# Convolution tap and attention-sum copies placed on ScalarE in a hybrid decoder layer

**Profile.** The page is one execution under the profiler, slowest core; times in us unless marked ns, Lnnn a source line. Parts: engine busy times, 40 slices in busy tenths (PEclk is TensorE's granted clock), DMA queues, the critical chain, the costliest instruction groups (busy, mean ns, idle before and its releaser), DMA issues.

```text
span 428.5 us, 7936 instructions
## 1 busy us (share of the span) xinstructions
PE 396.3 (92%) x3082; PEld 309.0 (72%) x3082; DVE 257.3 (60%) x555; ACT 182.0 (42%) x348; POOL 192.7 (45%) x133
## 2 busy tenths in 40 slices
PE   7799999999999999999899999998778999997586
PEld 6499766878777776667566677887666778995365
DVE  2735234999995588788877676699921252351312
ACT  5654247534532442357325733583605143352010
POOL 3547422590874445444545655393963404024020
PEclk9999999999999998999999999999969999998869
DMA  8645131131153221111111030020144200000102
GB/s 262 203 136 148 50 98 50 45 100 52 50 149 98 68 81 50 50 49 49 51 50 50 1 97 13 38 82 18 50 124 176 101 5 3 0 2 24 43 32 99
DMA packets 17205, 30.53 MB, mean 71 GB/s; under 512 B 3416, under 2 KB 3856, under 8 KB 17168
## 3 DMA queue, kind: packets, MB, share of 16 engines
q1 hardware_dynamic: 17168, 30.02, 22.7%
HBM read 27.92 MB, written 2.10 MB: 70 GB/s over the span
## 4 chain that ended last, share of the span: by engine, by line
PE 70%; DVE 18%; issue 4%; ACT 3%; POOL 2%; DMA 1%; SPq 0%; DVEq 0%; ACTq 0%; POOLq 0%
PE bank L627 42%; PE bank L590 5%; PE bank L726 4%; PE bank L742 4%; PE bank L646 4%; DVE arena L1283 2%; DVE arena L1223 2%; PE bank L709 2%; DVE arena L1347 2%; POOL rstd L1438 1%; PE bank L841 1%; PE bank L786 1%; DMA arena<-in_x 1%; PE bank L821 1%; DVE arena L1192 1%
## 5 line engine op out<-in xcount | busy, mean ns | idle before, releaser
L1432 POOL TENSOR_TENSOR w_lo<-w_raw,w_hi 128x1024 fp32r<-128x1024 f32 (+1 forms) x45 | 108.4, 2414 | 89.4 <-ACT w_hi L899 88.7
L904 ACT ACTIVATE arena<-bank 128x512 f32<-128x512 f32 (+5 forms) x83 | 42.9, 528 | 85.4 <-PE bank L590 20.9
L627 PE MATMUL bank<-w_hi,in_hi 128*128 128x512 f32 x176 | 72.5, 412 | 1.5 <-ACT w_hi L899 1.2
L627 PE MATMUL bank<-w_hi,in_lo 128*128 128x512 f32 x176 | 69.2, 393 | 0.0
L627 PE MATMUL bank<-w_lo,in_hi 128*128 128x512 f32 x176 | 69.2, 393 | 0.0
L627 PE MATMUL bank<-in_hi,w_hi 128*128 128x512 f32 (+2 forms) x168 | 66.3, 394 | 1.5 <-DVE in_lo L1132 1.0
L627 PE MATMUL bank<-in_hi,w_lo 128*128 128x512 f32 (+2 forms) x168 | 64.3, 383 | 0.0
L627 PE MATMUL bank<-in_lo,w_hi 128*128 128x512 f32 (+2 forms) x168 | 64.2, 382 | 0.1
L1518 POOL TENSOR_SCALAR arena<-arena,small 128x128 f32<-128x128 f32 (+3 forms) x32 | 35.1, 1104 | 62.8 <-DVE small L1266 62.5
L899 ACT ACTIVATE w_hi<-w_raw 128x1024 fp32r<-128x1024 f32 (+1 forms) x45 | 46.9, 1047 | 26.9 <-PE bank L627 20.4
L995 ACT ACTIVATE arena<-arena,small 128x128 f32<-128x128 f32 (+3 forms) x32 | 20.9, 654 | 59.5 <-DVE small L1241 59.4
(11 more groups left out here) (176 smaller groups left out, 588.9 us busy)
## 6 DMA issues: line engine op xcount, KB each, us to landing
w_raw<-in_w_in SPq DMA_DIRECT2D x36, 512.0 KB, 3.6
arena<-in_x SPq DMA_DIRECT2D x8, 512.0 KB, 5.4
w_raw<-in_w_out SPq DMA_DIRECT2D x8, 512.0 KB, 3.7
out<-arena SPq DMA_DIRECT2D x8, 256.0 KB, 2.0
w_raw<-in_w_in SPq DMA_DIRECT2D x1, 288.0 KB, 6.6
consts<-constants SPq DMA_DIRECT2D x1, 144.0 KB, 3.9
gate<-constants SPq DMA_DIRECT2D x1, 80.0 KB, 6.0
dnw<-in_dn_norm_w SPq DMA_DIRECT2D x1, 64.0 KB, 5.4
```

Source lines behind the costliest of these rows:

```text
L627: ins = nc.tensor.matmul(dst, a, b, start=(k == k_tiles(name)[0] and m == 0), stop=(k == k_tiles(name)[-1] and m == 2))
L904: nc.scalar.activation(dst, at_bank(key)[:, :] if src is None else src, func, **kw).then_inc(free(key), 1)
L1432: nc.gpsimd.tensor_tensor(w_lo[:, u % SPLIT_RING, 0:n], w_raw[:, u % RAW_RING, 0:n], w_hi[:, u % SPLIT_RING, 0:n].bitcast(F32), ALU.subtra ...
```

**Timings so far.**

| what | value |
|---|---|
| median of 3 runs | 431.62 us (431.05 to 431.95) |
| the profiled execution | 430.24 us, its span 428.5 us |
| TensorE busy | 396.3 us, 92% |
| VectorE busy | 257.3 us, 60% |
| ScalarE busy | 182.0 us, 42% |
| GpSimd busy | 192.7 us, 45% |
| mean granted TensorE clock | 0.971 |
| TensorE, VectorE, ScalarE busy in 140 to 285 us | 142.5, 109.2, 69.1 us |
| granted clock in 165 to 180 us | 0.89 |
| first tap on VectorE (L1281) | 12 instructions, 0.48 to 0.78 us |
| the other taps (L1283) | 36 instructions, 43.0 us, median 0.75 us |

**Reference program.**

```python
hn = rms_norm(h, ln_w)
proj = hn @ w_in                       # aq ak av ag | iq ik iw | dq dk dv dz | db da
o_a = dsa_sparse_attention(rms_norm(aq), rms_norm(ak), av, iq, layer_norm(ik), iw) * silu(ag)

def causal_depthwise_conv(x, w):       # w: [4 taps, channels]
    return lax.conv_general_dilated(x, w[:, None, :], window_strides=(1,),
        padding=[(3, 0)], dimension_numbers=("NWC", "WIO", "NWC"),
        feature_group_count=x.shape[-1])

qkv = silu(causal_depthwise_conv(concat([dq, dk, dv]), dn_conv_w))
o_d = chunk_gated_delta_rule(l2_norm(q), l2_norm(k), v, sigmoid(db), g(da))
o_d = rms_norm(o_d, dn_norm_w) * silu(dz)
h = h + concat([o_a, o_d]) @ w_out
```

**Patch.** ScalarE writes the last tap (the unshifted one, i = 3) of each of the twelve convolution tiles into `conv_out`: after the four evictions of a group it multiplies its own copies in `conv_in` by the tap. VectorE adds the other three taps onto that; its plain multiply by tap 0 is gone, and it waits for `tapped` where it waited for the eviction. The copy of the attention sums out of bank 7 goes from VectorE to ScalarE, at the same place of the plan.

```diff
--- before.py
+++ after.py
@@ -453,7 +453,7 @@
             sem(n) for n in ("nmx_ready", "exp_done", "r_ready", "prob_normed", "av_done"))
         q_scale_ready = sem("q_scale_ready")
         mix_hi_ready, mix_lo_ready = sem("mix_hi_ready"), sem("mix_lo_ready")
-        conv_done, conv_silu = sem("conv_done"), sem("conv_silu")
+        conv_done, conv_silu, tapped = sem("conv_done"), sem("conv_silu"), sem("tapped")
         k_squared, k_summed, q_summed = sem("k_squared"), sem("k_summed"), sem("q_summed")
         decay_ready, eps_q_ready, bk_ready = sem("decay_ready"), sem("eps_q_ready"), sem("bk_ready")
         intra_done, intra_masked, qe_done = sem("intra_done"), sem("intra_masked"), sem("qe_done")
@@ -953,6 +953,13 @@
                             if n:
                                 act.wait_ge(conv_done, 4 * (n - 1) + j + 1)
                             copy_out(key, conv_in[:, j, 3:])
+                    if name in ("dk", "dq", "dv"):
+                        n = ("dk", "dq", "dv").index(name)
+                        for j in range(4):
+                            tap = R_CONV + 12 * (TAPS - 1) + ("dq", "dk", "dv").index(name) * 4 + j
+                            wait_out(act, (name, j))
+                            nc.scalar.activation(conv_out[:, 4 * n + j, :], conv_in[:, j, 3:], ACT.Copy,
+                                                 scale=cols[:, tap:tap + 1]).then_inc(tapped, 1)
                 elif kind == "miscT":
                     copy_out(s, misc[:, :, :].rearrange("p t n -> p (t n)"), src=at_bank(s)[:, 0:NT * MISC])
                 elif kind == "gates":
@@ -1001,6 +1008,11 @@
                         if i >= 2:
                             wait_av(act, i - 2)
                         copy_out(s, probT[:, i % 2, 0:n], src=at_bank(s)[:, 0:n])
+                elif kind == "omix":
+                    qb = a[0]
+                    wait_full(act, ("O", qb))
+                    nc.scalar.activation(gate[:, 0:4, qb * P:(qb + 1) * P], heads(bank[7][:, :]), ACT.Copy).then_inc(
+                        free(("O", qb)), 1)
                 elif kind == "silu":
                     n = ("dk", "dq", "dv").index(a[0])
                     for j in range(4):
@@ -1248,11 +1260,6 @@
                             wait_av(dve, i - 2)
                         wait_full(dve, s)
                         nc.vector.tensor_copy(probT[:, i % 2, 0:n], at_bank(s)[:, 0:n]).then_inc(free(s), 1)
-                elif kind == "omix":
-                    qb = a[0]
-                    wait_full(dve, ("O", qb))
-                    nc.vector.tensor_copy(gate[:, :, qb * P:(qb + 1) * P], heads(bank[7][:, :])).then_inc(
-                        free(("O", qb)), 1)
                 elif kind == "gated":
 
                     j = a[0]
@@ -1267,7 +1274,7 @@
                 elif kind == "conv":
                     name, j = a
                     n = ("dk", "dq", "dv").index(name)
-                    wait_out(dve, (name, j))
+                    dve.wait_ge(tapped, 4 * n + j + 1)
                     if n == 0 and j == 0:
                         dve.wait_ge(pool_const, 3)
                     y = conv_out[:, 4 * n + j, :]
@@ -1278,10 +1285,9 @@
                         c = R_CONV + 12 * i + tile
                         return cols[:, c:c + 1]
 
-                    link(nc.vector.tensor_scalar(y, conv_in[:, j, 0:SEQ], tap(0), None, ALU.mult))
-                    for i in range(1, TAPS):
+                    for i in range(TAPS - 1):
                         ins = nc.vector.scalar_tensor_tensor(y, conv_in[:, j, i:i + SEQ], tap(i), y, ALU.mult, ALU.add)
-                        if i < TAPS - 1:
+                        if i < TAPS - 2:
                             link(ins)
                     ins.then_inc(conv_done, 1)
                 elif kind == "dQ":
```

**Predicted.** TensorE was taken as the limit from 140 to 285 us. The terms +1.3 - 0.4 + 0.6 + 0.3 - 1.2 - 0.3 gave +0.3 us, and 431.8 us was predicted, range 429.3 to 433.8 us.

**Outcome.** The kernel now needs 1.0% more time.

The changed kernel takes 435.14 us (434.34 to 436.03, 5 runs) against 431.05 us (429.20 to 431.95, 5 runs): the ratio is 1.0102, with a 95% interval of 1.0069 to 1.0135. It is slower by 4.1 us, outside the range that was given. The profiled execution took 434.34 us, with a span of 432.6 us.

What follows compares the result with a forecast made beforehand.

Steps and rivals of the forecast that it cites:

- 2.2 us of idle TensorE time: Three ScalarE bursts of four tap copies ahead of attention: TensorE waits 1.3 us more after dk, 0.6 dq, 0.3 dv.
- TensorE is the limit and at most 2.5 us of its idle time could be gained: From 140 to 285 us: TensorE busy 142.5 of 145 us, so at most about 2.5 us of idle time can go.
- The burst behind the dk evictions delays an exponential, and behind it the reciprocal, top-k and convolution: Exponential at 149.76 us starts 1.9 us later; less 0.6 us saved, TensorE's wait near 157 us grows by 1.3 us.
- The second convolution gives back 0.4 us: After the first convolution at 154.52 us, the second was to return 0.4 us of the dk burst's cost.
- The dq burst holds up the product of probabilities and values by 0.6 us: Probability copy at 188.77 us slips 1.3 to 1.8 us and holds up the product at 190.09 us by about 0.6 us.
- the dv burst costs 0.3 us: The four tap copies behind the dv evictions on ScalarE were to cost perhaps 0.3 us.
- The sums' bank is freed at once by an idle ScalarE, 1.2 us back: Copy of attention sums, moved to ScalarE, was to run at once and take 1.2 us off TensorE's waits.
- 0.3 us of small waits: Besides the sums' bank, small waits of TensorE were to go, a gain of 0.3 us.
- The clock as a tail of the forecast: Longer gaps near 150 to 158 us lengthen the clock drop at 165 to 180 us: 433.5 us; chance of slower 0.36.

**Why the prediction was wrong.**

The forecast was 431.8 us, a slowdown of 0.2 us from 431.62 us, within 429.3 to 433.8 us. The kernel took 435.14 us. The main cause is the three bursts of four tap copies, placed on ScalarE directly ahead of the attention steps' exponentials and copies. With the whole change kept and the same twelve copies laid one per projection unit, the kernel took 430.86 us, 4.3 us less, and stood level with the kernel before (ratio 1.0008). The amount of ScalarE's work is therefore not the cause.

The forecast saw the bursts, and nearly their price: 2.2 us of idle TensorE time, of which 2.7 us came. The steps that failed are what stood against them and what was left out. It took 1.5 us off, because an idle ScalarE would free the sums' bank at once and small waits would go; nothing came back. And its sum held nothing for a longer time at the low clock, which took 1.7 us.

The stretch from the start of the first dq unit to the start of the last ag unit, with most of the attention in it, adds up in eight kernels. Stretch, idle time and clock are those of the one profiled execution, whose time is given beside the median. The lost clock is the sum over 2 us windows of length times one minus the granted clock; the last column is the stretch less both.

| kernel | median us | profiled us | stretch | TensorE idle | clock lost | rest |
|---|---|---|---|---|---|---|
| before | 431.05 | 430.24 | 122.9 | 2.35 | 1.7 | 118.9 |
| whole change | 435.14 | 434.34 | 126.8 | 4.71 | 3.4 | 118.7 |
| only the sums' copy moved | 436.23 | 436.23 | 127.8 | 4.32 | 5.1 | 118.4 |
| only the taps moved, in bursts | 434.64 | 437.67 | 128.0 | 4.50 | 5.1 | 118.4 |
| whole change, taps spread | 430.86 | 432.09 | 123.5 | 1.57 | 3.4 | 118.5 |
| before, with the bursts as extra work | 440.91 | 443.32 | 133.6 | 6.82 | 8.5 | 118.3 |
| only the taps moved, spread | 429.11 | 430.16 | 119.2 | 0.50 | 0 | 118.7 |
| only the sums' copy moved, ahead of the exponential | 430.12 | 428.62 | 120.1 | 1.28 | 0 | 118.8 |

So in the profiled executions the whole change lost 2.4 us in idle TensorE time and 1.7 us in clock, and 3.9 us in the stretch. Point by point:

- **TensorE is the limit and at most 2.5 us of its idle time could be gained: right.** VectorE dropped 10.7 us of work, and the stretch grew. It is no bound on the time, though: where both the idle time and the clock drop went (taps moved and spread, sums' copy on VectorE), the stretch was 3.8 us shorter than before.
- **The burst behind the dk evictions delays an exponential, and behind it the reciprocal, top-k and convolution: right in mechanism, size somewhat over.** The wait grew from 0.46 to 1.36 us, 0.9 us where 1.3 was forecast. The tap copies took 0.71 us each but started 0.61 us apart, as the price of 0.6 us had it.
- **The second convolution gives back 0.4 us: right in size, its cause not shown.** The waits of 0.24 and 0.19 us are gone. They were gone too where the bursts came as extra work and VectorE kept all four taps.
- **The dq burst holds up the product of probabilities and values by 0.6 us, and the dv burst costs 0.3 us: another wait in both, the first size near by luck, the second mis-sized.** They cost 0.76 and 1.00 us. I followed the product of probabilities and values, which needs the copied data. The wait came at the score product, which needs a PSUM bank that the delayed copy had not yet emptied.
- **The sums' bank is freed at once by an idle ScalarE, 1.2 us back, and 0.3 us of small waits: wrong, and the largest miss among the waits.** ScalarE was idle, but inside its order: the next instruction was an exponential that waited for VectorE, and the sums' copy stood behind it. The waits on this copy were 1.46 us before and 1.59 us after. With the sums' copy alone moved the kernel took 436.2 us; with it moved and put ahead of the exponential, 430.1 us. The Trainium skill's page "Perfetto Trace Analysis", section "Tensor Engine Instruction (MATMUL, LD_WEIGHTS)", calls ScalarE, VectorE and GpSimd strict FIFO, which means that each runs its instructions in the order given. The trace agrees: with the sums' copy alone moved, the copy at 213.03 us started when the exponential of 212.32 us was done, after 2.70 us of idle ScalarE ahead of both.
- **The clock as a tail of the forecast: right in kind, wrongly weighed.** A longer time at the low clock was named as the way to 433.5 us. In the profiled executions it cost 1.7 us more than before, as much as that way assumed, and the sum held nothing for it. TensorE ran at 0.78 and then 0.50 of the full clock from 160 us on, after 1.36 us of idle time. The Trainium skill, page "TensorE: Matmul & The Clock Gate", section "Part 1: The HAM clock gate (the "warmup" mystery)", lists two states of this clock, 1.2 and 2.4 GHz. The trace agrees, with 0.50 in the windows that lie wholly in a drop and 1.00 outside.

The parts of the change do not add. Alone, the burst taps cost 4.4 us and the sums' copy 6.0 us over the kernel before as it ran beside them (430.25 us); together they cost 4.1 us. By the table the stretch grew by 4.9 and 5.1 us with either part alone and by 3.9 us with both; of the 6.1 us between, idle time is 1.8 us and the clock 5.1 us (the last column goes the other way). On the idle time: the waits for the sums' copy were 1.34 and 1.88 us where VectorE kept its full convolution, and 0.82 and 0.58 us in the whole change, whose shorter convolution lets the exponential ahead of the copy start sooner. They were 0.81 and 0.57 us with the taps spread, so the bursts are not needed for that. With the bursts in place, putting the sums' copy back on VectorE gained nothing measurable (ratio 1.0098 against 1.0102). Without them it was worth about 1.75 us (429.11 against 430.86 us), a difference at the edge of the intervals.

What stays open is why the clock drops in one place and not in another. The kernel before dropped at 168 us after waits of 0.46, 0.24 and 0.19 us; with the sums' copy moved ahead of the exponential, waits of 0.46, 0.26 and 0.19 us in the same places were followed by no drop. Nor is it fixed for one kernel: over 19 executions of the kernel before, the mean granted clock of a launch went from 0.964 (433.41 us) to 0.980 (428.84 to 429.44 us). So the clock column holds for its execution alone. The medians of that mean were 0.975 in these 19, 0.968 in the five of the whole change and 0.970 in the ten with its taps spread. How much of the 4.1 us and of the 4.3 us is clock is thus not settled; the idle time, 2.4 us lost by the whole change and 3.1 us regained by spreading its taps, is.

**What to carry to other kernels.**

Work moved to a less busy engine is paid at its place in that engine's order: find what stands right behind it, and what stands right ahead of it and waits. Split it into pieces and lay them where the engine idles under long TensorE work, and put a copy that frees a bank ahead of instructions that wait for others. Where TensorE is the limit, count its idle gaps and the granted clock, not the busy time taken off the other engines, and look at the clock of several executions before a loss is put down to it.

**What the runs showed of the hardware.**

The low clock costs as much as the gaps. From the kernel before to the one with the bursts as extra work, idle time rose by 4.5 us and the clock's loss by 6.8 us; the longest drop ran at 0.50 from 240 to 250 us. And both fell together, to 0.5 us and nothing, in the one kernel that was faster than before, the one with the taps spread and the sums' copy on VectorE, at a ratio of 0.9956.

That kernel shows a limit of this reckoning too: its stretch was 3.8 us shorter than before, but its time only 0.4% less. In its profiled execution 157.6 us came after the stretch (428.4 - 270.8), against 155.1 us before (428.5 - 273.4), among them a wait of 5.97 us in place of 4.76 us ahead of L786. VectorE's four copies ahead of that wait took 6.22 us together, and 5.37 us before. Why they took longer was not tried; waits of 5.94 to 5.96 us were also seen in three other kernels. The clock has a part as well: by windows of 10 us it lost 13.1 us from 290 us on, against 11.7 us before.
